# A hybrid decoder layer on eight cores: stick-breaking keys and values are projected inside the stick-breaking stage

## Chip, cores and metric

The kernel runs on all 8 cores of one Trainium2 chip; each core computes 256 of the 2048 output rows. The metric is device microseconds of the slowest core, from its first to its last instruction and what lies around them.

## What is computed

One layer: two groups of heads read the same normalised input, their outputs are mixed, and a feed-forward block follows. The part that the change touches:

```python
u = rmsnorm(h, attn_pre_norm[l])
q_g, k_g, v_g, a_g, b_g, z_g, q_s, k_s, v_s = jnp.split(u @ w_in[l], split_idx, axis=-1)
y_g = gated_deltanet(...)
y_s = stick_breaking(q_s, k_s, v_s, sb_norm_w[l])
...
# stick_breaking, 8 heads of 64, strictly causal:
zs = jnp.einsum("bhqd,bhkd->bhqk", q_blk, k) * scale
log_1m = jnp.where(mask, jax.nn.log_sigmoid(-zs), 0.0)
log_surv = lax.cumsum(log_1m, axis=3, reverse=True) - log_1m
att = jnp.exp(jnp.where(mask, jax.nn.log_sigmoid(zs) + log_surv, -jnp.inf))
return jnp.einsum("bhqk,bhkd->bhqd", att, v)
...
o = rmsnorm(o, norm_w)
```

So the weight of a key is its sigmoid times the product of (1 - sigmoid) over all later keys: a running product from the last key to the first, which the kernel does with VectorE's scan.

## The kernel before, in words

Each core takes the 2064 rows that end with its own 256 (two more rows in front of these, the halo, feed a convolution later). The rows are 17 row tiles: tile 0 has 16 rows, the others 128. Four stages follow one another, each with its own buffers and a barrier behind it: `project_in` (line 95), `delta_net`, `stick_breaking` (line 1210), `out_and_ffn`.

Precise matmuls are made of rounded ones: ScalarE rounds a tensor to its high part (fp32r), VectorE subtracts that for the low part, and TensorE adds hi x hi, hi x lo and lo x hi.

`project_in` normalises and transposes the input into u_hi and u_lo, which stay on chip, and then makes tiles of 128 projected channels. A long tile covers all 2064 rows in five blocks of columns (272, 512, 512, 384, 384), with 24 matmuls each (line 443: 8 parts of the contraction, 3 passes); a short one covers the last 264 rows alone (24 matmuls of 264). The order is the list TILES: 17 long tiles (4 stick-breaking keys, 4 gated keys, 4 gated values, 4 stick-breaking values, 1 of gates) with 12 short ones set between them. The first two long tiles (AHEAD) are worked on while the input still comes in. ScalarE evacuates each block (lines 281 and 283), rounds the weights of a tile three further on (`hi`, line 265), and does the SiLU of filtered tiles (line 289); VectorE splits weights (`lo`, line 359) and filters gated tiles with four taps (lines 418 and 421); SP's one queue loads weights and stores finished tiles (line 199). Every stick-breaking key and value tile goes to DRAM (1,032 KB each).

`stick_breaking` reads these back. It takes 17 items in order: each of 8 heads with each half of the 256 own rows, and one item for the halo rows of all heads. An item covers all its keys at once: scores in groups of 512 keys (two matmuls over 128 array rows, with the high and low keys stacked, lines 1653 and 1654), two sigmoids (lines 1534, 1535), one scan of up to 2064 elements (line 1613), the weights on GpSimd (line 1463), transposes on TensorE (line 1664), a copy on VectorE (line 1376), and products with the values (line 1677: 128 stationary columns, 64 moving). Values are first turned by transposes (line 1629). The halo item has its own scores (line 1640) and products (line 1688), with 16 stationary columns. `schedule` (an order written out by hand) lets scores run two items ahead.

In the file after it `out_and_ffn` (line 1725 on) begins by loading y_t and weights.

## Time and profile before

| what | us |
|---|---|
| runs of the kernel (3) | 1246.32, 1270.56, 1282.45; median 1270.56 |
| profiled execution, span of the slowest core | 1248.0 (all cores: 1221.9 to 1248.0) |
| TensorE busy in the span | 1084.8 (87%) |
| VectorE, ScalarE, GpSimd busy | 635.7, 485.7, 282.5 |
| input projection / gated stage / stick-breaking / output and feed-forward | about 0 to 460 / to 725 / to 984 / to 1248 |

The profiled execution's own time is its span, 1248.0 us on the slowest core. All times in rows are microseconds from the start of that span unless they are marked ns. PE is TensorE's matmul side, PEld its weight loads, DVE VectorE, ACT ScalarE, POOL GpSimd, SP the engine that issues DMAs; "L443" is line 443 of the kernel. A busy TensorE is not one at its peak: matmuls overlap, so their pace is read from start to start. PEclk is the clock that TensorE was granted, as a share of 2.4 GHz (0.50 is 1.2 GHz).

### The profile page before, as it was taken

To read this page: it belongs to the slowest core of one execution; us is meant where nothing else is said; L and a number is where in the kernel's file an instruction comes from. 1 tells how busy PE (TensorE), PEld (TensorE's weight loads), DVE (VectorE), ACT (ScalarE), POOL (GpSimd) and SP (SyncE) were. 2 spreads that over 40 slices of the span, in tenths; PEclk is the share of its full clock that TensorE was granted. 3 is DMA by queue.
4 is the path that set the end of the run, shared out by engine and by line. 5 is a ranking of instruction groups with operands and counts; after the bars stand their busy time and mean duration, and the time that the engine had idled before them with its cause. 6 is when DMAs were issued, how large, how long until landed. Compare 5 with 4: busy or idle time off the path is not lost. (4 is left out here: it accounts for less than half of the span.)

```text
span 1248.0 us, 17837 instructions; the slowest of 8 cores (1221.9 to 1248.0 us)
## 1 busy us (share of the span) xinstructions
PE 1084.8 (87%) x6898; PEld 976.8 (78%) x6898; DVE 635.7 (51%) x961; ACT 485.7 (39%) x1036; POOL 282.5 (23%) x377
## 2 busy tenths in 40 slices
PE   4999999999999977787899737988989388999996
PEld 4798999899998965567898626887576377999995
DVE  5543445433100002869693426767465437999742
ACT  5532222232231116543333235455221257666642
POOL 3100000000000007751211124244374003444300
PEclk9999999999999998887998957778859688999998
DMA  5451432244311017641111075432000462556561
GB/s 187 137 149 41 113 87 73 72 109 108 110 56 41 35 73 168 155 110 47 38 29 25 1 154 156 130 87 73 1 1 1 142 217 83 175 184 186 184 171 34
DMA packets 83171, 122.99 MB, mean 99 GB/s; under 512 B 36400, under 2 KB 61888, under 8 KB 79120
## 3 DMA queue, kind: packets, MB, share of 16 engines
q1 hardware_dynamic: 83088, 121.86, 35.6%
q8 instruction: 55, 0.90, 0.3%
q14 instruction: 28, 0.23, 0.1%
HBM read 97.78 MB, written 24.05 MB: 98 GB/s over the span
## 5 line engine op out<-in xcount | busy, mean ns | idle before, releaser
L443 PE MATMUL i_acc<-i_u_hi,i_w_hi 128*128 128x384 f32 (+3 forms) x776 | 267.7, 345 | 0.0
L443 PE MATMUL i_acc<-i_u_lo,i_w_hi 128*128 128x384 f32 (+3 forms) x776 | 267.6, 345 | 0.0
L443 PE MATMUL i_acc<-i_u_hi,i_w_lo 128*128 128x512 f32 (+3 forms) x736 | 252.4, 343 | 0.0
L443 PEld LDWEIGHTS i_acc<-i_u_hi,i_w_hi 128*128 128x128 f32 x776 | 147.4, 190 | 12.1 <-DVE i_u_lo L377 0.2
L443 PEld LDWEIGHTS i_acc<-i_u_lo,i_w_hi 128*128 128x128 f32 x776 | 147.3, 190 | 11.6
L443 PEld LDWEIGHTS i_acc<-i_u_hi,i_w_lo 128*128 128x128 f32 x736 | 140.2, 190 | 10.9
L359 DVE TENSOR_TENSOR i_w_lo<-i_w_raw,i_w_hi 128x1024 fp32r<-128x1024 f32 x26 | 31.9, 1226 | 206.8 <-ACT i_w_hi L265 206.8
L1917 DVE TENSOR_TENSOR f_w_lo<-f_w_raw,f_w_hi 128x1024 fp32r<-128x1024 f32 (+1 forms) x76 | 97.0, 1276 | 47.6 <-ACT f_w_hi L1842 47.4
L1677 PE MATMUL s_b_o<-s_v,s_a_t 128*128 128x64 f32 (+1 forms) x528 | 91.5, 326 | 17.7 <-DVE s_a_t L1376 17.6
L1677 PEld LDWEIGHTS s_b_o<-s_v,s_a_t 128*128 128x128 f32 (+1 forms) x528 | 86.5, 244 | 23.0 <-DVE s_a_t L1376 20.9
L1978 PE MATMUL f_b_acc<-f_u_lo,f_w_hi 128*128 128x258 f32 x352 | 100.2, 285 | 0.0
L1978 PE MATMUL f_b_acc<-f_u_hi,f_w_hi 128*128 128x258 f32 x352 | 100.0, 284 | 0.0
L1463 POOL TENSOR_TENSOR s_a_row<-s_a_row,s_c_row 128x512 f32<-128x512 f32 (+5 forms) x76 | 80.1, 1085 | 87.8 <-DVE s_c_row L1613 87.4
L1978 PE MATMUL f_b_acc<-f_u_hi,f_w_lo 128*128 128x258 f32 x352 | 99.6, 283 | 0.0
L1842 ACT CAST f_w_hi<-f_w_raw 128x1024 fp32r<-128x1024 f32 (+1 forms) x76 | 77.2, 1017 | 28.4 <-PE f_b_acc L1978 23.5
L283 ACT ACTIVATE i_out<-i_acc 128x512 f32<-128x512 f32 (+3 forms) x53 | 26.1, 497 | 153.2 <-PE i_acc L443 147.0
L1613 DVE TENSOR_TENSOR_SCAN s_c_row<-s_c_row,s_floor 128x1936 f32<-128x1936 f32 (+1 forms) x16 | 70.5, 4407 | 9.7 <-POOL s_floor_halo L1441 8.2
L1376 DVE COPY s_a_t<-s_b_t 128x512 f32<-128x512 f32 (+2 forms) x72 | 43.0, 609 | 51.4 <-PE s_b_t L1664 51.4
L1978 PEld LDWEIGHTS f_b_acc<-f_u_hi,f_w_lo 128*128 128x128 f32 x352 | 66.8, 190 | 0.0
L1978 PEld LDWEIGHTS f_b_acc<-f_u_hi,f_w_hi 128*128 128x128 f32 x352 | 66.7, 189 | 0.0
L1978 PEld LDWEIGHTS f_b_acc<-f_u_lo,f_w_hi 128*128 128x128 f32 x352 | 66.6, 189 | 0.0
L1534 ACT ACTIVATE s_c_row<-s_b_z 128x512 f32<-128x512 f32 (+4 forms) x76 | 43.3, 570 | 53.6 <-PE s_b_z L1640 26.8
(236 smaller groups left out, 2154.6 us busy)
## 6 DMA issues: line engine op xcount, KB each, us to landing
f_w_raw<-w_units SPq DMA_DIRECT2D x68, 512.0 KB, 4.0
proj<-i_out SPq DMA_DIRECT2D x16, 1032.0 KB, 5.7
i_w_raw<-w_in SPq DMA_DIRECT2D x29, 512.0 KB, 7.5
s_pair_raw<-proj SPq DMA_DIRECT2D x8, 1032.0 KB, 11.8
i_stage<-h SPq DMA_DIRECT2D x16, 512.0 KB, 4.4
g_chunk<-proj SPq DMA_DIRECT2D x16, 512.0 KB, 5.2
s_k_raw<-proj SPq DMA_DIRECT2D x14, 516.0 KB, 7.9
f_w_raw<-w_units SPq DMA_DIRECT2D x8, 384.0 KB, 4.1
```

The source lines that it names most:

```text
L283: nc.scalar.activation(out[:, s, off:off + w], acc[a % NB][:, 0:w], ACT.Silu if kind == "z" else ACT.Copy).then_inc(acc_used, 1)
L359: nc.vector.tensor_tensor(w_lo[:, s], w_raw[:, s], w_hi[:, s].bitcast(F32), ALU.subtract).then_inc(wl_ok, 1)
L443: last = nc.tensor.matmul(acc[a % NB][:, 0:w], wt[:, s, k], u[:, k, off:off + w], start=(j == 0), stop=(j == len(parts) - 1))
L1376: nc.vector.tensor_copy(to[:, skip:], bank("weights", e)[:, skip:t1 - t0, 0:n]).then_inc(ev_ok, 1)
L1463: nc.gpsimd.tensor_tensor(a_row[0:n, r, lo:hi], a_row[0:n, r, lo:hi], c_row[0:n, r, lo + 1:hi + 1], ALU.mult).then_inc(att_ok, 1)
L1534: nc.scalar.activation(c_row[0:n, r, lo:hi], z, ACT.Sigmoid, scale=-float(DH) ** -0.5)
L1613: nc.vector.tensor_tensor_scan(out=line, data0=line, data1=limit[:, ::-1], initial=1.0, op0=ALU.mult, op1=ALU.max).then_inc(scan_ok, 1)
L1677: last = nc.tensor.matmul(b_o[:, slot], a_t[0:w, (own_base[i] + j) % 3, t - t0], v[0:w, t, hd * DH:(hd + 1) * DH], start=(t == 0), stop=(t ...
L1842: nc.scalar.copy(w_hi[:, un % SPLIT, 0:n], w_raw[:, un % RAW, 0:n]).then_inc(wh_ok, 1)
L1917: nc.vector.tensor_tensor(w_lo[:, un % SPLIT, 0:n], w_raw[:, un % RAW, 0:n], w_hi[:, un % SPLIT, 0:n].bitcast(F32), ALU.subtract).then_inc ...
L1978: last = nc.tensor.matmul(result(r)[:, 0:n], w[:, s, k], right(k, v), start=(first and i == 0), stop=(final and i == len(parts) - 1))
```

## The change

The eight tiles of stick-breaking keys and values leave `project_in`. u_hi and u_lo are written to DRAM instead (`spill`, ten DMAs, 16.9 MB), and `stick_breaking` is rewritten: it goes through the keys in six blocks from the last to the first (256 columns, four times 384, 272), loads the block's u again, projects the block's values and keys (41 projections of 24 matmuls: 17 for values, one to a row tile and 512 wide; 24 for keys, one to a pair of heads and block), and works on 53 units. A unit is one pair of heads with one half of the own rows and one key block, or the halo rows with one key block. A unit's scores are three matmuls for each head, over the 64 array rows of that head; TensorE issues all of the first head's, then all of the second's. Products have the values as 64 stationary columns and 256 moving ones, first all of one head's, then the other's. What a later key block leaves of the stick is carried to the next (`carry`), and the outputs of key blocks are added on VectorE (`add`). The list EVENTS sets the one order of all engines: behind each projection about 1.4 units. The weights (8 units of 512 KB) come through two raw slots and stay on chip in halves.

The diff, cut to its core:

```diff
+KEY_BLOCKS = [(15, 17), (12, 15), (9, 12), (6, 9), (3, 6), (0, 3)]
+KEY_COLS = 3 * P
...
-LONG_TILES = ([("sb_k", 0), ("sb_k", 1)] + [("k", i) for i in range(GH)] + [("v", i) for i in range(GH)]
-              + [("sb_k", 2), ("ab", 0), ("sb_k", 3)] + [("sb_v", i) for i in range(4)])
+LONG_TILES = [("k", i) for i in range(GH)] + [("ab", 0)] + [("v", i) for i in range(GH)]
 SHORT = ("q", "z", "sb_q")
...
+TILES += SHORT_TILES[len(LONG_TILES) - 2:]
...
+            def spill(b, part):
+                off, w = IN_BLOCKS[b]
+                sp.wait_ge(ul_ok, 2 * BLOCK_TILES[b][1])
+                src = (u_hi, u_lo)[part][:, :, off:off + w]
+                sp.dma_start(u_d[part, :, :, off:off + w], src.bitcast(F32)).then_inc(u_out, 16)
...
                 if m != AB:
                     store(m)
+                if m < 2 * NB:
+                    spill(m // 2, m % 2)
...
+            silu(0)
...
+            dve.wait_ge(tr_ok, 2 * NT)
+            for m in range(AHEAD):
+                dve.wait_ge(acc_used, last_turn[m] + 1)
+                w, o = taps(m), result(m)
+                nc.vector.tensor_scalar(o, out[:, m], w[:, H:H + 1], None, ALU.mult).then_inc(tap_ok, 1)
...
-def stick_breaking(nc, proj, proj_q, norm_col_d, ident_d, strict_d, strict_halo_d, own_head_d, y_t):
+def stick_breaking(nc, u_d, proj_q, w_sb, norm_pair_d, ident_d, head_ones_d, strict_d, strict_halo_d, y_t):
...
+    EVENTS = []
+    credit, j = 0.0, 0
+    for i in range(len(PROJ)):
+        EVENTS.append(("proj", i))
+        credit = min(credit + 1.4, 2.0)
+        while j < NU and credit >= 1 and key_proj(j) < i:
+            EVENTS.append(("unit", j))
+            j, credit = j + 1, credit - 1
+    EVENTS += [("unit", k) for k in range(j, NU + 4)]
...
+            def load_w(n):
+                if n >= 2:
+                    sp.wait_ge(wl_ok, n - 1)
+                sp.dma_start(w_raw[:, n % 2], w_sb[n]).then_inc(w_in[n % 2], 16)
...
+            for n in range(4, W_UNITS):
+                load_w(n)
+            load_u(1)
...
+                pool.wait_ge(scan_ok, j + 1)
+                nc.gpsimd.tensor_tensor(a_row[0:n, r, 0:heads, 0:w], a_row[0:n, r, 0:heads, 0:w],
+                                        c_row[0:n, r, 0:heads, 1:w + 1], ALU.mult).then_inc(att_ok, 1)
...
+                nc.scalar.activation(c_row[0:n, r, 0:heads, 0:w], z[0:n, 0:heads, 0:w], ACT.Sigmoid, scale=-float(DH) ** -0.5)
+                nc.scalar.activation(a_row[0:n, r, 0:heads, 0:w], z[0:n, 0:heads, 0:w], ACT.Sigmoid,
+                                     scale=float(DH) ** -0.5).then_inc(sig_ok, 1)
...
+                for e in range(heads):
+                    line = c_row[0:n, r, e, 0:w + 1][:, ::-1]
+                    last = nc.vector.tensor_tensor_scan(out=line, data0=line, data1=limit[:, ::-1], initial=1.0,
+                                                        op0=ALU.mult, op1=ALU.max)
...
+            def project(i):
+                kind, b, n = PROJ[i]
+                s, a = b % 2, acc[i % 2]
+                if i >= 2:
+                    pe.wait_ge(taken_ok, i - 1)
...
+                    for x, (lt, rt) in enumerate(((0, 0), (0, 1), (1, 0))):
+                        last = nc.tensor.matmul(to, left[lt], right[rt], start=(k == 0 and x == 0),
+                                                stop=(k == KT - 1 and x == 2))
...
+            def scores(j):
...
+                if j:
+                    pe.wait_ge(sig_ok, j)
...
+                    for e in range(2):
+                        for n, (left, right) in enumerate(((q_hi, k_hi), (q_lo, k_hi), (q_hi, k_lo))):
+                            dims = slice(e * DH, (e + 1) * DH)
+                            last = nc.tensor.matmul(z[:, e, 0:w], left[dims, p, f * P:(f + 1) * P], right[dims, p, 0:w],
+                                                    start=(n == 0), stop=(n == 2))
...
+            def turn(j):
...
+                        last = nc.tensor.transpose(turned[0:rows, e, x * P:x * P + n], a_row[0:n, r, e, c0:c0 + rows],
+                                                   ident[0:n, 0:n])
...
+            def gather(j):
...
+                    for e in range(2):
+                        for x, qs, first, final in steps:
+                            rows, h = ROWS_OF[tiles[x]][1], 2 * p + e
+                            last = nc.tensor.matmul(to[e * DH:(e + 1) * DH, qs],
+                                                    v[0:rows, b % 2 * TILES_IN + x, h * DH:(h + 1) * DH],
+                                                    a_t[0:rows, g % 2, e, x, qs], start=first, stop=final)
...
+            for kind, n in EVENTS:
+                if kind == "proj":
+                    project(n)
+                    continue
...
+                if n < NU:
+                    scores(n)
+                if 0 <= n - 2 < NU:
+                    turn(n - 2)
+                if 0 <= n - 3 < NU:
+                    gather(n - 3)
...
+            for p in range(PAIRS):
+                pe.wait_ge(sq_ok, p + 1)
+                nc.tensor.matmul(sums[p], head_ones[:], sq[:, p], start=True, stop=True).then_inc(sum_ok, 1)
```

## Rows read from the trace of the kernel before

**Rows 1.** Windows by stage: each engine's busy us (instructions), PEclk, DMA share, GB/s.

```profile
0.00:460.50 460.50, 439.92 (x2458) 400.72 (x2458) 151.02 (x130) 132.28 (x216) 19.58 (x44) 0.99 0.32 92
...
725.00:984.00 259.00, 207.07 (x1098) 167.53 (x1098) 152.63 (x165) 102.05 (x224) 107.58 (x103) 0.76 0.29 73
```

**Rows 2.** The same view, three short stretches of the stick-breaking stage.

```profile
788.00:798.00 10.00, 8.83 (x71) 7.89 (x69) 7.99 (x9) 7.02 (x18) 4.83 (x6) 1.00 0.88 273
...
866.90:869.90 3.00, 0.00 (x1) 0.00 (x0) 3.00 (x4) 1.99 (x6) 0.52 (x1) 0.98 0.00 0
...
870.00:878.00 8.00, 8.00 (x39) 7.88 (x39) 2.58 (x5) 0.00 (x0) 3.84 (x5) 0.50 0.00 0
```

**Rows 3.** Timeline of ScalarE, end of the input projection: start, us, instruction, idle before.

```profile
437.86 0.49 ACT L283 ACTIVATE i_out<-i_acc 128x384 f32<-128x384 f32 x1 [3.73 <-PE i_acc L443]
440.95 0.40 ACT L283 ACTIVATE i_out<-i_acc 128x272 f32<-128x272 f32 x1 [2.60 <-PE i_acc L443]
446.44 0.60 ACT L283 ACTIVATE i_out<-i_acc 128x512 f32<-128x512 f32 x1 [5.09 <-PE i_acc L443]
...
456.22 0.49 ACT L283 ACTIVATE i_out<-i_acc 128x384 f32<-128x384 f32 x1 [3.62 <-PE i_acc L443]
460.45 0.49 ACT L283 ACTIVATE i_out<-i_acc 128x384 f32<-128x384 f32 x1 [3.73 <-PE i_acc L443]
```

**Rows 4.** Groups by line and shape, input projection: busy us, mean ns, idle.

```profile
L421 DVE SCALAR_TENSOR_TENSOR i_out<-i_stage,i_conv_w,i_out 128x2064 f32<-128x2064 f32 x24 | 56.9, 2369 | 0.8
...
L359 DVE TENSOR_TENSOR i_w_lo<-i_w_raw,i_w_hi 128x1024 fp32r<-128x1024 f32 x26 | 31.9, 1226 | 206.8 <-ACT i_w_hi L265 206.8
...
L265 ACT CAST i_w_hi<-i_w_raw 128x1024 fp32r<-128x1024 f32 x29 | 30.2, 1041 | 0.0
...
L289 ACT ACTIVATE i_out<-i_out 128x2064 f32<-128x2064 f32 x8 | 15.4, 1931 | 61.0 <-DVE i_out L421 61.0
...
L418 DVE TENSOR_SCALAR i_out<-i_stage,i_conv_w 128x2064 f32<-128x2064 f32 x8 | 10.3, 1289 | 0.0
```

**Rows 5.** DMA issues by line: count, KB each, median us to landing.

```profile
i_w_raw<-w_in SPq DMA_DIRECT2D x29, 512.0 KB, 7.5
```

**Rows 6.** Timeline of TensorE near the end of the stick-breaking stage.

```profile
966.22 1.24 PE L1677 MATMUL s_b_o<-s_v,s_a_t 16*128 16x64 f32 x8
967.30 0.61 PE L1664 MATMUL s_b_t<-s_ident,s_a_row 128*128 128x128 f32 x4
967.75 1.00 PE L1677 MATMUL s_b_o<-s_v,s_a_t 128*128 128x64 f32 x8
968.59 0.61 PE L1664 MATMUL s_b_t<-s_ident,s_a_row 128*128 128x128 f32 x4
```

**Rows 7.** Timeline of TensorE, scores of the halo item.

```profile
892.46 6.19 PE L1640 MATMUL s_b_z<-s_pair_raw,s_q_halo 128*16 128x512 f32 x16
```

**Rows 8.** Timeline of TensorE in the gated stage, 64 stationary columns.

```profile
691.55 1.15 PE L1137 MATMUL g_b_u<-g_u,g_y 128*64 128x64 f32 x16
```

**Rows 9.** Groups by line and shape, stick-breaking stage.

```profile
L1463 POOL TENSOR_TENSOR s_a_row<-s_a_row,s_c_row 128x512 f32<-128x512 f32 x40 | 51.0, 1299 | 0.0
...
L1613 DVE TENSOR_TENSOR_SCAN s_c_row<-s_c_row,s_floor 128x2064 f32<-128x2064 f32 x8 | 37.0, 4625 | 1.4 <-ACT s_a_row L1535 1.2
...
L1376 DVE COPY s_a_t<-s_b_t 128x512 f32<-128x512 f32 x48 | 32.9, 686 | 44.2 <-PE s_b_t L1664 44.1
...
L1535 ACT ACTIVATE s_a_row<-s_b_z 128x512 f32<-128x512 f32 x48 | 30.6, 637 | 0.0
```

**Rows 10.** Timeline at the start of the stick-breaking stage.

```profile
725.24 1.09 SPq L1389 DMA_DIRECT2D s_q_raw<-proj_q  x2
...
733.54 0.70 PE L1653 MATMUL s_b_z<-s_k_st,s_q_hi 128*128 128x400 f32 x1 [17.44 <-DVE s_k_st L1546]
```

**Rows 11.** Timeline at the end of the stick-breaking stage.

```profile
971.34 0.59 ACT L1521 COPY s_o<-s_b_o 128x512 f32<-128x512 f32 x1 [10.70 <-PE s_b_o L1677]
...
983.95 0.37 SPq L1788 DMA_DIRECT2D f_y_raw<-y_t  x1
```

More of the change, by code:

```diff
@@ L180, in project_in, with result @@
                 behind[after[n * len(after) // len(shares)]].append(share)
+        def result(m):
+            return stage[:, m, H:] if m < AHEAD else out[:, m % 2, 0:width(m)]
         @block.sync
         def _(sp):
+            def spill(b, part):
[3 more added lines that the diff above has]
+                sp.dma_start(u_d[part, :, :, off:off + w], src.bitcast(F32)).then_inc(u_out, 16)
             def load_w(m):
@@ L1474, in _ @@
+            for kind, j in EVENTS:
+                if kind == "unit" and j < NU:
+                    stick(j)
+                    weights(j)
         @block.scalar
         def _(act):
-            def split(hd, piece):
-                cols = slice(piece * PIECE, (piece + 1) * PIECE)
-                if piece == 0:
-                    act.wait_ge(qk_in[hd % 2], 64 * (hd // 2) + (64 if hd % 2 else 32))
-                    if hd >= 2:
-                        act.wait_ge(z_ok, own_base[ITEMS.index((hd - 1, 0))])
-                    nc.scalar.copy(q_hi[:, hd % 2], q_raw[:, hd % 2])
-                if hd == 0:
-                    act.wait_ge(first_in[piece], 32)
-                nc.scalar.copy(k_st[:, hd % 2, cols], k_raw[:, hd % 2, cols]).then_inc(hi_ok, 1)
@@ new lines, in _ @@
+            for n in range(5):
+                hi(n)
+            act.wait_ge(q_in, 16)
+            nc.scalar.copy(q_hi[:], q_raw[:, :, HALO:]).then_inc(qh_ok, 1)
+            for kind, n in EVENTS:
+                if (kind, n) == ("unit", 2):
+                    act.wait_ge(halo_q_in, 16 * SBH)
+                    nc.scalar.copy(qh_hi[:, :, 0:HR], qh_raw[:]).then_inc(qh_ok, 1)
+                if kind == "proj":
+                    take(n)
+                    hi(5 + n)
+                elif n < NU:
+                    sigmoids(n)
@@ new lines, in _ @@
+            act.wait_ge(added_ok, len(SUMS))
+            act.wait_ge(carry_ok, NU)
+            act.wait_ge(att_ok, NU)
+            for p in range(PAIRS):
+                nc.scalar.activation(sq[:, p], o[:, p], ACT.Square).then_inc(sq_ok, 1)
+            for p in range(PAIRS):
+                act.wait_ge(sum_ok, p + 1)
+                nc.scalar.activation(ln[:, p], sums[p], ACT.Ln, scale=1.0 / DH, bias=eps[:]).then_inc(ln_ok, 1)
+            act.wait_ge(ln_ok, PAIRS)
+            act.wait_ge(t_ok, NU)
@@ L1657, in transposes @@
-            def transposes(i, j):
-                e, n, r = base[i] + j, rows(i), i % SLOTS
-                pe.wait_ge(att_ok, e + 1)
-                wait_bank(pe, "weights", e)
-                t0, t1 = groups[i][j]
-                for t in range(t0, t1):
-                    r0, w = KT_ROWS[t]
-                    last = nc.tensor.transpose(bank("weights", e)[0:w, t - t0, 0:n], a_row[0:n, r, r0:r0 + w],
-                                               ident[0:n, 0:n])
-                last.then_inc(t_ok, 1)
@@ L1668, in product @@
-            def product(i, j):
-                (hd, _), slot = ITEMS[i], own[i] % O_HALF
-                pe.wait_ge(ev_ok, base[i] + j + 1)
-                if j == 0 and own[i] == O_HALF:
-                    pe.wait_ge(o_ok, 1)
-                t0, t1 = groups[i][j]
-                for t in range(t0, t1):
-                    w = KT_ROWS[t][1]
-                    last = nc.tensor.matmul(b_o[:, slot], a_t[0:w, (own_base[i] + j) % 3, t - t0],
-                                            v[0:w, t, hd * DH:(hd + 1) * DH], start=(t == 0), stop=(t == key_tiles(i) - 1))
-                last.then_inc(av_ok, 1)
@@ L1681, in halo_product @@
-            def halo_product():
-                n = key_tiles(HALO_ITEM)
-                pe.wait_ge(ev_ok, base[HALO_ITEM + 1])
-                wait_bank(pe, "halo_av", 0)
-                for t in range(n):
-                    w = KT_ROWS[t][1]
-                    last = nc.tensor.matmul(flat(bank("halo_av", 0))[0:HR], a_t_halo[0:w, t], v[0:w, t],
-                                            start=(t == 0), stop=(t == n - 1))
-                last.then_inc(avh_ok, 1)
-            behind = []
@@ new lines, in turn @@
+            def turn(j):
+                b, p, f = UNITS[j]
+                r = j % ROW_SLOTS
+                n, heads = (HR, 1) if p == HALO_UNIT else (P, 2)
+                pe.wait_ge(att_ok, j + 1)
+                if j:
+                    pe.wait_ge(ev_ok, j)
+                for e in range(heads):
+                    for x, t in enumerate(tiles_of(b)[0:n_tiles(j)]):
+                        rows, c0 = ROWS_OF[t][1], off(b, t)
+                        last = nc.tensor.transpose(turned[0:rows, e, x * P:x * P + n], a_row[0:n, r, e, c0:c0 + rows],
+                                                   ident[0:n, 0:n])
+                last.then_inc(t_ok, 1)
```

760 lines of the change are left out of this document (362 added, 398 removed).

## Prediction

> **What bounds the kernel now.** I read the stages first, as stretches of one view with busy time and granted clock [rows 1]. In the input projection TensorE is busy for 439.9 of 460.5 us at clock 0.99: that stage lasts as long as its matmuls. In the stick-breaking stage (725 to 984) TensorE is busy for 207 of 259 us at clock 0.76, VectorE for 153, GpSimd for 108, ScalarE for 102: nothing is full. So the change carries matmuls from a stage where each costs its full time into one where TensorE has gaps and a low clock; the question is how much of the 180 us of moved work those gaps take up.
>
> Next I read why the clock is low there [rows 2]. From 788 to 798 the engine was fed and had 1.00. It then stood still from 866.9 to 869.9, and had 0.50 over the whole of 870 to 878 although it was busy throughout. A gap of three microseconds is therefore dear: what comes after it runs at 1.2 GHz.
>
> **Taken out of the input projection.** Eight long tiles leave (four of stick-breaking keys, four of values). ScalarE's evacuations of the last long tile show the pace [rows 3]: one tile is 460.45 - 437.86 = 22.59 us; a block 512 wide takes 5.49, 384 wide 4.23, 272 wide 3.09, for 24 matmuls each. 8 x 22.59 = 180.7 us go, all of it on the path.
>
> **Its new end.** Five short tiles now follow one another behind the last gated value tile. A short tile is 24 matmuls 264 wide, 3.0 us. Let T be the end of that value tile's matmuls. VectorE splits one weight (to T + 2.8), then filters: 1.29 + 3 x 2.37 = 8.4 us [rows 4], to T + 11.2. ScalarE, in order, waits there for the SiLU (1.93, T + 13.1) before it can round the next weights (1.04) and VectorE split them (1.23): T + 15.4. TensorE has finished three short tiles at T + 9 and waits 6.4 us. The last weights are issued behind the store that waited for the same SiLU; with 7.5 us to land [rows 5] they are split at T + 22.9, 1.5 us late. Together 8 us (0 if the waits hid, 15 with a clock of 0.50 behind them). The smaller last store I count at nothing, as I do the filtering of the first two tiles: ScalarE waits about 10 us for it, but TensorE has a whole 22.6 us tile to do before it wants a bank back. The ten spills of u (16.9 MB) stand in SP's one queue between weight loads that are issued at least two tiles ahead; if that cover fails, see rival three. So this stage changes by -180.7 + 8 = -172.7 us.
>
> **The new stick-breaking stage: TensorE's list.** I price its instructions at full clock.
> Projection: 17 value tiles at 5.49, 16 key tiles 384 wide at 4.23, four at 3.09, four 256 wide at 2.91 (the 272 scaled): 93.3 + 91.7 = 185 us.
> Scores: three matmuls for each head instead of two stacked ones. At 4.23/24 = 0.176 for 384 columns, 0.129 for 272 and 0.12 or less for the first block, 48 units of six are 45.5 us; the five halo units (12 matmuls each, over the same widths) 10.
> Transposes: four take 967.75 - 967.30 = 0.45 [rows 6]; 279 of them 31.4 us.
> Products with values: float32, two instructions each. The halo scores show such a stream [rows 7]: 16 instructions, 448 columns on average, 6.19 us, or 0.387; for 256 columns 0.221. 120 products twice 0.221, and 24 of half the width in the first block: 58.3 us. The halo's 120 are only two columns wide; 16 instructions with 64 stationary columns took 1.15 us [rows 8]: 240 x 0.072 = 17.3.
> Four final sums: 1.8. The list is 349 us.
>
> Changes of shape: a run of eight products that began with a 16-row form took 967.30 - 966.22 = 1.08, the usual run 968.59 - 967.75 = 0.84 [rows 6]. The 0.24 is the nearest price for going from full-array work to half-array work and back. 53 score runs and 29 product runs do so: 82 x 0.24 = 20 us (0 to 40).
>
> At the scores a rule speaks on the order. The rows show matmuls on the same array rows one behind the other, 0.176 apart; the new scores of one head all lie on the same half of the rows, so I count them one by one. The Trainium skill (TensorE: Matmul & The Clock Gate, Part 3: Packing small matmuls) says that matmuls in different row or column groups run at the same time; with one head issued after the other only the last of the first head and the first of the second could pair. By the row the list stays 349 us, by the rule it would be 332 (rival one). No row here has such a pair.
>
> **What lies around the list.** Nothing else is full: for a block of nine units TensorE needs 3 x 5.49 + 4 x 4.23 = 33.4 for projections and 30.3 for units. VectorE's scans (4625/2064 = 2.24 ns per element, so 0.86 for 385), copies and low parts come to some 28 us, ScalarE to 24, GpSimd (1299/512 = 2.54 ns per element, 1.95 for 768) to some 20 [rows 9]. The loop that carries the stick from unit to unit (two scans 1.7, weights 1.95, small copies 0.5) is 4.2 us against 7.1 of TensorE's. These lie beside TensorE. On the path are:
> - Start. The first matmul came 8.3 us after the first DMA issue before [rows 10]. Now weights pass through two raw slots: landing 7.5, rounding 1.04, split 1.23, so a pair of units per 9.8 us. The eight are ready at 10 + 3 x 9.8 = 39, and the first block ends 3 us later, at 42. The second block of u, 3.1 MB, is issued only behind the last weights; at the 273 GB/s of 788 to 798 [rows 2] it takes 11 us: ready at 47. Bounds 36 to 52.
> - The list without the first block (27.4 us of it): 322. Shape changes: 20.
> - Where two units follow one another with no product between, the second's scores wait for ScalarE to empty the only score buffer: about 1 us a block, 5 in all (0 to 10).
> - The tail: the last six units have no projection beside them, and run at the loop's pace of 3.3 a unit: 5 us over the list. Behind the last (halo) scores come sigmoids, scan, weights, transposes, copy, the tiny products and the addition, 9 us; then squares, sums, logarithm, exponential, scaling, store and change of stage, 13.5 us. Before, 984.0 - 971.3 = 12.6 us lay behind the last product [rows 11].
> - Clock: no gap over 2.6 us is planned once u is there, so 1.00, except behind the halo's tiny products and in the tail: 8 us (0 to 50).
>
> Sum: 47 + 322 + 20 + 5 + 14 + 13.5 + 8 = 429.5 against 259: +170.5. With -172.7 the whole changes by -2 us: 1248.0 - 2 = 1246. The gated stage and the last one keep their work. The profiled execution (1248.0) stands at the low end of the three runs shown (1246.3 to 1282.5, median 1270.6); the forecast is on its scale, and a change under 2%, 25 us, is about what a measurement of this kernel can't tell from none.
>
> **Rivals.**
> One, faster: the halves of the array do pair at the border of the two heads, shape changes cost nothing and the weights come as early as the lower bound. One score matmul in six (7.6 us) and one product in six (9.4) are hidden, 20 and 8 more go: 1246 - 45 = 1201. For it: the 0.24 comes from one odd form. Against it: nothing here shows two halves at once. The Trainium skill's rule on groups named above is its mechanism.
> Two, slower: the granted clock. What decides is whether waits in the units leave TensorE still for some 2.6 us or more between projections; then the units run as this stage does now, at 0.76. The units are 349 - 185 = 164 us; 164 x (1/0.76 - 1) = 52, less the 8 counted: 1290. For it: the stage's clock today, and transposes that keep 0.50 for eight busy microseconds. Against it: a dense projection of 4 to 5.5 us stands before almost every unit.
> Three, slower: the spills hold up the weight loads. 16.9 MB at 273 GB/s are 62 us in one queue; half of it not hidden is 31: 1277. Against it: loads have two tiles of lead.
> That the work doesn't move at all is excluded by the tile list: the eight tiles are gone from it.
>
> **How the numbers follow.** Forecast 1246 (1223 to 1273 for itself): chance 0.42. Rival one 0.26, two 0.27, three 0.05. Faster by over 2%: 0.22 from rival one and 0.06 from a forecast that overpaid: 0.28. Slower: 0.23 from two, 0.03 from three, 0.04 from an underpaid forecast: 0.30. Within 2%: 0.42. Range: from rival one's 1201 to a little beyond rival two: 1200 to 1300.
>
> **What would show it.** In the new profile: the first window ends near 288; the stick-breaking one is some 430 long, with TensorE the waited-for engine in its middle; projections hold 5.5 and 4.2 us; eight products' worth of half-array runs show 0.24 at each border; its clock lies above 0.95. A clock near 0.8 there is rival two. Scores of the second head that start while the first's last still runs are rival one. The forecast is wrong if the middle waits for GpSimd or VectorE, or if weights come late outside the two places named.

## The result and the profile after

The changed kernel takes 1199.3 us (median of 4 runs, 1197.0 to 1203.3); the kernel before, run beside it, takes 1246.3 to 1282.5 (median of 4 runs 1258.8). In some executions of any of these kernels one half or both halves of the chip have a lower granted clock and the time is some per cent longer; the medians in this document count such executions, the ratios leave them out. The ratio is 0.9603, 95% interval 0.9562 to 0.9644: faster by 4%. I had forecast 1246 us, within 2%; 1199.3 lies just below my range of 1200 to 1300. The later runs were made on chips (0, 8 and 10) where the kernel before takes 1236 to 1238 us, so their ratios to it are compared, not their times.

Windows by stage of the kernel after (core 0, the slowest), columns as in [rows 1]; the last line is the middle of the stick-breaking stage:

```profile
0.00:292.00 292.00, 261.69 (x1498) 238.32 (x1498) 141.22 (x122) 106.43 (x169) 19.32 (x44) 0.97 0.54 162
292.00:542.70 250.70, 204.66 (x1518) 181.36 (x1518) 152.60 (x428) 106.06 (x367) 92.71 (x175) 0.88 0.34 74
542.70:916.40 373.70, 338.94 (x2147) 273.40 (x2147) 157.53 (x230) 106.42 (x173) 96.82 (x178) 0.93 0.20 61
916.40:1195.30 278.90, 248.35 (x1824) 241.76 (x1824) 173.25 (x238) 145.24 (x230) 50.83 (x57) 0.83 0.48 152
...
600.00:890.00 290.00, 284.74 (x1869) 230.42 (x1868) 134.60 (x195) 82.34 (x133) 86.29 (x151) 1.00 0.10 30
```

The reader is to see three things. The input projection now ends at 292.0 (290.4 to 297.3 on the eight cores), counted to the next stage's first DMA; counted so, it ended at 463.5 to 466.1 before: about my -172.7 us. The stick-breaking stage is 373.7 us long where I had 429.5. In its middle TensorE is busy for 284.7 of 290 us at clock 1.00, where the old stage had 207 of 259 at 0.76. From 600 to 870 the list of waits has a single entry for TensorE's matmuls, 3.5 us:

```profile
PE s_z L1691 <- ACT s_a_row L1508: 3.5, 5, 0.9
```

So the mechanism that I had (TensorE binds, the clock comes back) is there, and the sum is 56 us too long. TensorE's timeline of one pair's products and one unit's scores (core 0) shows where; each line is a run of instructions alike, with its start, its length and their number:

```profile
659.27 2.00 PE L1737 MATMUL s_b_o<-s_a_t,s_v 128*64 128x256 f32 x12
661.20 0.50 PE L1668 MATMUL s_acc<-s_w_hi,s_u 128*128 128x512 f32 x1
...
666.87 0.45 PE L1691 MATMUL s_z<-s_k_hi,s_q_hi 64*128 64x384 f32 x2
667.15 0.34 PE L1691 MATMUL s_z<-s_k_hi,s_q_lo 64*128 64x384 f32 x2
667.33 0.34 PE L1691 MATMUL s_z<-s_k_lo,s_q_hi 64*128 64x384 f32 x2
667.60 0.88 PE L1705 MATMUL s_turned<-s_ident,s_a_row 128*128 128x128 f32 x6
```

A unit issues three matmuls of one head (high and low parts of queries and keys: high with high, low with high, high with low) and then the same three of the other, yet the trace has them as three groups of two: their records start at 666.874 and 666.884, 667.154 and .170, 667.329 and .339. Both heads run side by side from the first matmul to the last. From the scores' start to that of the transposes it is 0.73 us; I had priced 6 x 0.176 + 0.24 = 1.30. The twelve product records (six float32 products, two records each) take 1.93 us from their start to the projection's (I had 2.65 + 0.24 = 2.89): the first head's start at 659.275, .542, .758, and with its third, at 659.764, the second head's chain begins, then they alternate.

With one start-to-start reading for every run of matmuls, a middle key block (blocks start at 641.6, 700.3 and 759.0) comes to 58.7 us:

| part of a middle block, us | priced | measured |
|---|---|---|
| 7 projections | 33.4 | 34.4 |
| 8 units' scores, with change of shape | 10.4 | 5.8 |
| transposes | 5.7 | 7.1 |
| 4 pairs' products, with change of shape | 11.6 | 7.7 |
| halo scores | 2.1 | 2.1 |
| halo products (48 records) | 3.5 | 1.6 |
| waits | 1.0 | in the above |
| sum | 67.7 | 58.7 |

### The profile page after: what moved, and what is told of

It reads as the page before. It is cut to its first block and busy times, and to the rows that moved or that the text cites. A ratio compares the mean times of both kernels' runs of the same rounds, so it can differ in the third digit from the quotient of the medians.

```text
span 1195.3 us, 18210 instructions; the slowest of 8 cores (1174.0 to 1195.3 us)
## 1 busy us (share of the span) xinstructions
PE 1053.6 (88%) x6987; PEld 934.8 (78%) x6987; DVE 624.6 (52%) x1018; ACT 464.2 (39%) x938; POOL 259.7 (22%) x453
## 5 line engine op out<-in xcount | busy, mean ns | idle before, releaser
L476 PE MATMUL i_acc<-i_u_hi,i_w_hi 128*128 128x512 f32 (+3 forms) x456 | 156.7, 344 | 7.6 <-DVE i_w_lo L381 7.6
L476 PE MATMUL i_acc<-i_u_lo,i_w_hi 128*128 128x512 f32 (+3 forms) x456 | 155.6, 342 | 0.0
L476 PE MATMUL i_acc<-i_u_hi,i_w_lo 128*128 128x384 f32 (+3 forms) x416 | 140.9, 339 | 0.0
L1462 POOL TENSOR_TENSOR s_a_row<-s_a_row,s_c_row 128x768 f32<-128x768 f32 (+5 forms) x53 | 73.6, 1389 | 194.3 <-DVE s_c_row L1567 194.3
L1668 PE MATMUL s_acc<-s_w_hi,s_u 128*128 128x512 f32 x272 | 93.1, 413 | 20.3 <-DMA s_u<-u_d 18.5
L476 PEld LDWEIGHTS i_acc<-i_u_hi,i_w_hi 128*128 128x128 f32 x456 | 87.8, 193 | 14.6 <-DVE i_w_lo L381 8.0
L1668 PE MATMUL s_acc<-s_u,s_w_hi 128*128 128x384 f32 (+2 forms) x384 | 90.9, 323 | 0.0
L1876 ACT CAST f_w_hi<-f_w_raw 128x1024 fp32r<-128x1024 f32 (+1 forms) x76 | 77.1, 1016 | 33.5 <-PE f_b_acc L2012 27.7
L476 PEld LDWEIGHTS i_acc<-i_u_hi,i_w_lo 128*128 128x128 f32 x416 | 80.5, 194 | 5.5
L1567 DVE TENSOR_TENSOR_SCAN s_c_row<-s_c_row,s_floor 128x385 f32<-128x385 f32 (+2 forms) x84 | 71.9, 895 | 10.1 <-POOL s_c_row L1449 9.3
L1668 PEld LDWEIGHTS s_acc<-s_u,s_w_hi 128*128 128x128 f32 x384 | 65.3, 188 | 3.5 <-issue 3.2
```

Of the source, the lines that this page charges most:

```text
L476: last = nc.tensor.matmul(acc[a % NB][:, 0:w], wt[:, s, k], u[:, k, off:off + w], start=(j == 0), stop=(j == len(parts) - 1))
L1462: nc.gpsimd.tensor_tensor(a_row[0:n, r, 0:heads, 0:w], a_row[0:n, r, 0:heads, 0:w], c_row[0:n, r, 0:heads, 1:w + 1], ALU.mult).then_inc(at ...
L1567: last = nc.vector.tensor_tensor_scan(out=line, data0=line, data1=limit[:, ::-1], initial=1.0, op0=ALU.mult, op1=ALU.max)
L1668: last = nc.tensor.matmul(to, left[lt], right[rt], start=(k == 0 and x == 0), stop=(k == KT - 1 and x == 2))
L1876: nc.scalar.copy(w_hi[:, un % SPLIT, 0:n], w_raw[:, un % RAW, 0:n]).then_inc(wh_ok, 1)
```

## Experiments

All diffs are against the kernel after the change. Stage lengths are medians over the eight cores, from a stage's first DMA issue to the next one's.

| kernel | us, median | ratio to before (95%) | projection | stick-breaking |
|---|---|---|---|---|
| before, again | 1238.0 | 1.0001 (0.998 to 1.002) | 464.9 | 243.5 |
| after, again | 1186.6 | 0.9608 (0.9585 to 0.9631) | 291.1 | 371.8 |
| same rows | 1210.3 | 0.9769 (0.9725 to 0.9813) | 291.8 | 396.3 |
| all columns | 1196.4 | 0.9644 (0.9610 to 0.9678) | 292.4 | 380.6 |
| heads in turn | 1171.7 | 0.9472 (0.9419 to 0.9525) | 292.1 | 357.9 |
| one by one | 1253.3 | 1.0120 (1.0082 to 1.0159) | 292.5 | 436.2 |
| six per head | 1220.8 (one run) | | 292.2 | 407.7 |
| thin projection | 1068.9 (one run) | | 291.9 | 252.2 |
| double spill | 1201.6 | 0.9727 (0.9707 to 0.9747) | 307.5 | 368.2 |
| tuned | 1174.3 | 0.9501 (0.9480 to 0.9523) | 301.1 | 354.6 |
| first block and tail | 1165.9 | 0.9411 (0.9370 to 0.9452) | 287.6 | 355.9 |

The runs are from three chips. A stage that an edit leaves as it was still differs a little between profiles: the stick-breaking stage of the double spill, 368.2, is the same work as the repeat's 371.8. Differences of 3 or 4 us in that stage show nothing.

**Is it the halves? The scores on the same rows.**

```diff
-    last = nc.tensor.matmul(z[:, e, 0:w], left[dims, p, f * P:(f + 1) * P], right[dims, p, 0:w],
+    last = nc.tensor.matmul(z[:, e, 0:w], left[0:DH, p, f * P:(f + 1) * P], right[0:DH, p, 0:w],
```

> Leaves out the second head's own scores: both heads of a pair read the first head's 64 rows of queries and keys, so that the two chains of three score matmuls have the same rows of the array; count, columns and order of the matmuls stay. Theory A (the second head's matmuls run beside the first head's over their whole length, although all of the first head's are issued ahead of them): a unit's scores go from 0.73 us to the 1.06 us of six matmuls one by one, 0.33 us more, eight times per full key block, about 14 us over the stage, 1213 us in all. Rival B (only the last matmul of one head and the first of the other overlap, as my prediction's rival one had it): about 0.15 us per unit, 7 to 8 us, 1207 us. Rival C (my sum was too long by its change of tile shape, not by the halves): no change, 1199 us, and 0.73 us per unit as before.

The timeline of TensorE (core 4) has six single matmuls 0.17 apart (the first takes 0.28):

```profile
700.00 0.44 PE L1691 MATMUL s_z<-s_k_hi,s_q_hi 64*128 64x384 f32 x1
700.28 0.33 PE L1691 MATMUL s_z<-s_k_hi,s_q_lo 64*128 64x384 f32 x1
700.46 0.33 PE L1691 MATMUL s_z<-s_k_lo,s_q_hi 64*128 64x384 f32 x1
700.63 0.33 PE L1691 MATMUL s_z<-s_k_hi,s_q_hi 64*128 64x384 f32 x1
700.80 0.33 PE L1691 MATMUL s_z<-s_k_hi,s_q_lo 64*128 64x384 f32 x1
700.97 0.34 PE L1691 MATMUL s_z<-s_k_lo,s_q_hi 64*128 64x384 f32 x1
```

A unit goes from 0.73 to 1.24 us, the stage grows by 24.5 us, the kernel by 0.0161 of 1238 = 20 us. Same instructions, same order; only the rows of the second head differ (the array's rows and the partitions that the operands come from, which this run can't tell apart). That is theory A, and more than its 14 us: I had subtracted a paired figure with its change of shape from an unpaired one without. What pairing hides is three whole matmuls, 3 x 0.17 = 0.51 a unit, 48 times.

**The same for the products.**

```diff
-    last = nc.tensor.matmul(to[e * DH:(e + 1) * DH, qs],
-                            v[0:rows, b % 2 * TILES_IN + x, h * DH:(h + 1) * DH],
+    last = nc.tensor.matmul(to[:, qs],
+                            v[0:rows, b % 2 * TILES_IN + x, p * P:(p + 1) * P],
```

> Leaves out the second head's place in the sum: each product of attention weights and values has all 128 columns of the pair's values in place of its head's 64, and the second head overwrites the first head's; count, moving columns and order of the matmuls stay. Theory A (side by side over the whole length): a pair's products go from about 1.85 us to the 2.65 us of twelve matmuls one by one, 0.8 us more, four times per full key block, about 18 us over the stage, 1217 us in all. Rival B (only at the border of the heads): one matmul's 0.2 to 0.25 us per pair, 6 to 9 us, 1207 us. Rival C (the halves save nothing): no change or a gain of up to 0.24 us per pair, as the tile shape no longer changes, 1193 to 1199 us.

```profile
708.39 2.76 PE L1737 MATMUL s_b_o<-s_a_t,s_v 128*128 128x256 f32 x12
```

From the start of this run (core 4) to the next instruction it is 2.69 us, and 10.0 for the four of a block against 7.7. The stage grows by 8.8 us, the time by 0.0036 of 1238 = 4.5 us: less than theory A's 18, because the issued order pairs the products only in part (below) and perhaps because full-width products are spared changes of shape: three of the block's four, with a full-array projection behind them, take 2.40 to 2.51 us, and the one with half-array scores behind it 2.69. The two intervals of the ratios overlap, so it is the stage and the row that tell: rival C falls, but in size this run alone would not tell A from B.

**Does the order matter? The heads in turn.**

```diff
-    for e in range(2):
-        for n, (left, right) in enumerate(((q_hi, k_hi), (q_lo, k_hi), (q_hi, k_lo))):
+    for n, (left, right) in enumerate(((q_hi, k_hi), (q_lo, k_hi), (q_hi, k_lo))):
+        for e in range(2):
...
-    for e in range(2):
-        for x, qs, first, final in steps:
+    for x, qs, first, final in steps:
+        for e in range(2):
```

> Issues the heads' matmuls in turn (first head, second head, first head, ...) in the scores and in the products; nothing else. Theory A (the engine pairs them whatever the order, but the second head's stream starts late in the products, 0.49 us after the first's in the one that I read): scores unchanged at 0.73 us per unit, products 1.85 to about 1.4 us per pair, 10 to 12 us off the stage, 1188 us. Rival D (the order decides, and issue by head costs most of the pairing): scores to about 0.55 and products to 1.3 us, 20 us or more off, 1175 us or below. Rival B (only the border overlaps as issued): a border at every matmul, so about half of the 104 us of scores and products goes, 1155 us.

Timeline of TensorE (core 4), scores, products, and the products of the last key block:

```profile
706.01 0.34 PE L1691 MATMUL s_z<-s_k_hi,s_q_lo 64*128 64x384 f32 x2
706.19 0.34 PE L1691 MATMUL s_z<-s_k_lo,s_q_hi 64*128 64x384 f32 x2
...
707.26 1.52 PE L1737 MATMUL s_b_o<-s_a_t,s_v 128*64 128x256 f32 x12
...
872.46 1.66 PE L1737 MATMUL s_b_o<-s_a_t,s_v 16*64 16x256 f32 x12
```

The scores keep their 0.72 to 0.73 us; the products fall from 1.93 to 1.45 us from their start to the next instruction, records now in pairs 0.007 us apart. Exactly theory A in the middle blocks (58.7 to 56.8 us). The last block, whose first tile has 16 rows, gives more than I expected; the kernel after (core 0) has there

```profile
879.67 3.23 PE L1737 MATMUL s_b_o<-s_a_t,s_v 16*64 16x256 f32 x12
```

Altogether 13.9 us come off the stage and 0.0136 of 1238 = 17 us off the time, a little more than the 10 to 12 of theory A; rival D's faster scores don't show.

**My count, made true: one head after the other.**

```diff
+    if e == 0 and n == 2:
+        last.then_inc(half_z, 1)
+        pe.wait_ge(half_z, HALF_Z.index(j) + 1)
...
+    if e == 0:
+        last.then_inc(half_o, 1)
+        pe.wait_ge(half_o, g + 1)
```

> The second head's first matmul waits for the end of the first head's last one, in the scores of every unit and in the products of every pair; nothing is left out. Theory A: both losses together, 0.33 us for each of about 43 units and 0.8 us for each of about 22 pairs, 32 us, and for each of these 65 waits the time from the end of a matmul to the start of the next across a semaphore, which no row of mine shows, up to 0.2 us: 32 to 45 us in all, 1231 to 1245 us, which is where my prediction stood (1246). Rivals B and C: 16 us or less and the waits, 1205 to 1225 us.

```profile
701.09 0.33 PE L1693 MATMUL s_z<-s_k_hi,s_q_lo 64*128 64x384 f32 x1
701.26 0.33 PE L1693 MATMUL s_z<-s_k_lo,s_q_hi 64*128 64x384 f32 x1
701.65 0.44 PE L1693 MATMUL s_z<-s_k_hi,s_q_hi 64*128 64x384 f32 x1
```

The stage is 436.2 us long, near my 429.5, and the ratio 1.012. It is 64 us above the repeat, more than the 32 to 45 that I expected, as pairing is worth 40 (below) and not 32, and the waits cost more than the 0.2 us I allowed. Each costs 0.33 us in the scores (core 4): a unit takes 1.57 here and 1.24 on the same rows (the start of the next matmul comes 0.39 behind the last one's where it was 0.17 without the wait, and the first one in a head is 0.11 longer). In the products the same wait fits: a pair takes 3.01 us, which less 0.33 is the 2.69 of all columns. There are 48 such units and 24 pairs, 24 us, so by my estimate a stage with one head after the other would be about 412 us without the waits: 40 of the 58 us between my 429.5 and the 371.8 of the repeat are pairing. That 436.2 lies so near 429.5 is chance, as it holds these 24 us of waits.

**How far does the engine look ahead? Six matmuls per head.** In the products the second head starts 0.49 us late, in the scores 0.01.

```diff
-    for n, (left, right) in enumerate(((q_hi, k_hi), (q_lo, k_hi), (q_hi, k_lo))):
+    for n, (left, right) in enumerate(((q_hi, k_hi), (q_lo, k_hi), (q_hi, k_lo)) * 2):
...
-                            start=(n == 0), stop=(n == 2))
+                            start=(n == 0), stop=(n == 5))
```

> Doubles the scores (each head's three matmuls twice, first all six of one head, then all six of the other), so that the second head's first matmul stands behind six in place of three; the sums come out doubled. In the products as issued, the second head's first starts 0.49 us behind the first head's, which is two instructions of 0.22 to 0.25 us of the six ahead of it; in the scores, with three ahead, 0.01 us. Theory A with a limit (a matmul for the free half starts when about four others stand ahead of it): the second head starts two matmuls late, 0.3 to 0.35 us behind the first, and a unit takes 1.45 to 1.55 us. Rival F (no such limit, the late start of the products has another cause): 0.01 us behind, 1.2 us per unit. Rival B (only the border): 1.9 us behind and 2.0 us per unit.

Timeline of TensorE, core 4; x2 is a pair:

```profile
691.96 0.44 PE L1691 MATMUL s_z<-s_k_hi,s_q_hi 64*128 64x384 f32 x1
692.24 0.33 PE L1691 MATMUL s_z<-s_k_hi,s_q_lo 64*128 64x384 f32 x1
692.41 0.33 PE L1691 MATMUL s_z<-s_k_lo,s_q_hi 64*128 64x384 f32 x1
692.42 0.49 PE L1691 MATMUL s_z<-s_k_hi,s_q_hi 64*128 64x384 f32 x2
692.71 0.38 PE L1691 MATMUL s_z<-s_k_hi,s_q_lo 64*128 64x384 f32 x2
692.87 0.39 PE L1691 MATMUL s_z<-s_k_lo,s_q_hi 64*128 64x384 f32 x2
693.04 0.34 PE L1691 MATMUL s_z<-s_k_hi,s_q_hi 64*128 64x384 f32 x1
```

The second head's first matmul starts with the first head's third, 0.46 us behind its first, and a unit takes 1.70 us where I had 1.45 to 1.55 (13.6 for eight). There is a limit, as theory A with a limit has it, but its number was one off: in both chains of six, these scores and the products as issued, the second head began when three of the first head's were still to start. What sets the limit, these runs don't show. Rivals F and B fall (0.01 and 1.9 us behind).

**Does TensorE bind the stage? A thin projection.**

```diff
-    for k in range(KT):
+    for k in range(1):
```

> Leaves out seven of the eight contraction parts of every projection of keys and values in the stick-breaking stage (three matmuls each in place of 24): 7/8 of their 185 us, 162 us of TensorE's list; all waits, evacuations, loads and units stay. Theory A (TensorE binds the middle of the stage, so the moved work pays its full price there until the units' own loop takes over): the stage falls from about 370 us to between 240 and 280, at a granted clock near the 0.76 that the stage had before, since the units then wait for each other again; total 1080 to 1110 us. Rival E (the projections lie in gaps of the units, and the stage lasts as long as its loop of scores, sigmoids, scan and weights): the stage stays above 340 us, total above 1160.

Windows of core 4, the stage and three of its blocks:

```profile
547.20:804.70 257.50, 184.63 (x1286) 129.95 (x1286) 155.04 (x230) 105.88 (x173) 95.58 (x178) 0.83 0.29 88
625.00:724.00 99.00, 87.09 (x678) 61.95 (x676) 76.09 (x104) 48.67 (x74) 48.85 (x82) 1.00 0.28 87
```

Of 162 us taken out of the list 120 leave the stage, and of 30.1 in a middle block 25.3 (58.7 to 33.4). The gaps of the units hide a quarter of the projections over the stage and a sixth in its middle: theory A. The stage, 252.2 us, lies in the 240 to 280 that I expected; the total is 11 us under, because I had counted from the first profile's 1199 and the kernel after takes 1186.6 on this chip. What I had wrong is the clock: 0.83 over the stage and 1.00 in its middle, not 0.76. So the units in their new form keep TensorE busy for 87 of 99 us, at full clock, with an eighth of the projections between them.

**Rival three: double spill.**

```diff
     sp.dma_start(u_d[part, :, :, off:off + w], src.bitcast(F32)).then_inc(u_out, 16)
+    sp.dma_start(u_more[part, :, :, off:off + w], src.bitcast(F32)).then_inc(u_out, 16)
```

> Stores each spilled part of u a second time, to a second DRAM tensor: 16.9 MB more in the queue of the weight loads; nothing left out. Theory A (the spills are hidden behind weight loads that are issued two tiles ahead): first stage within 3 us of its 292 to 294, total as the kernel after the change. Rival three of the prediction (spills hold up weight loads): with twice the bytes at least the 31 us that it named for half of one spill's time.

Neither number: the first stage grows by 16 us, to 307.5. TensorE waits no longer for split weights (7.2 us on core 3, 7.7 in the repeat). ScalarE's timeline and TensorE's list of waits (core 3) show what is held:

```profile
166.39 0.40 ACT L303 ACTIVATE i_out<-i_acc 128x272 f32<-128x272 f32 x1 [17.88 <-DMA proj<-i_out]
...
PE i_acc L477 <- ACT i_out L303: 14.6, 1, 14.6
```

A tile's store stands behind the spills; the evacuation into the same buffer waits for it. In the kernel after, repeated (core 3 too), the same evacuation already waits, and TensorE does not:

```profile
151.67 0.40 ACT L302 ACTIVATE i_out<-i_acc 128x272 f32<-128x272 f32 x1 [3.34 <-DMA proj<-i_out]
```

17.88 - 14.6 = 3.3: TensorE has work for the first 3.3 us of such a wait. With one spill the wait is 3.34 (3.2 to 3.7 on all cores): it is hidden, and its cover is used up to the last.

**The kernel after, once more; the kernel before, once more.** Both unaltered.

> The kernel after the change once more, unaltered, as a base for its companions, and for the last stage, which took 270 to 279 us in its first profile against 260 to 265 before and in four other kernels with the same code there. If the longer stage-to-stage pressure of the change causes that, it shows again: 270 us or more at a granted clock of 0.83 to 0.90. If it belonged to that execution or its chip: 260 to 265 us. The stick-breaking stage 362 to 374 us and its middle key blocks 58.7 us either way.

> The kernel before, unaltered, profiled beside its companions: its stages on the chip that runs them. If the gated stage's 246 to 256 us after the change against 255 to 261 before is the change's doing, it shows 255 to 261 here; if it is the first profile's, 246 to 256. The last stage 260 to 265, the stick-breaking stage 242 to 259, the projection 463 to 466. Ratio 1.00.

The stick-breaking and the last stage of the repeat (core 0), and the same two of the kernel before (core 0):

```profile
544.70:916.90 372.20, 333.35 (x2147) 269.00 (x2147) 157.62 (x230) 106.30 (x173) 96.66 (x178) 0.95 0.20 61
916.90:1178.80 261.90, 233.07 (x1824) 225.78 (x1824) 178.47 (x238) 145.15 (x230) 63.24 (x57) 0.94 0.53 162
```

```profile
719.60:965.20 245.60, 195.98 (x1098) 157.84 (x1098) 151.39 (x165) 102.31 (x224) 107.41 (x102) 0.79 0.29 77
965.20:1226.10 260.90, 233.27 (x1824) 226.02 (x1824) 178.72 (x238) 145.31 (x230) 63.44 (x57) 0.94 0.51 163
```

The last stage is 262 and 261 us at 0.94: the 279 us at 0.83 of the first profile are not the change's. The gated stage, whose work stays the same, took 259.2 us before and 250.6 after on the slowest cores of the first two profiles; here it is 253.9 and 251.5, so most of those 8.6 us were not the change's either. Between these two profiles the change is -172.5 us in the projection, -2.4, +126.6 in stick-breaking and +1.0 in the last stage: -47.3, beside 0.0392 of 1236 = 48 us in the timed runs.

**Towards a better version.** First three edits at once, on top of the heads in turn:

```diff
+                if n == 5:
+                    load_u(1, parts=(0,))
-            load_u(1)
+            load_u(1, parts=(1,))
...
-                if (kind, n) == ("unit", 2):
+                if (kind, n) == ("unit", 8):
                     act.wait_ge(halo_q_in, 16 * SBH)
...
-    TILES += [tile] + SHORT_TILES[n:n + 1]
+    first = (0, 2, 3, 5, 6, 8, 9, 12)[n:n + 2]
+    TILES += [tile] + SHORT_TILES[first[0]:first[1]]
```

> Heads issued in turn, and three waits shortened: the second block of u is loaded in two halves, the first ahead of the last two weights; the rounding of the halo's queries, which now holds the third unit's sigmoids until eight small loads land, comes at the ninth unit; and three short tiles in place of five follow the last gated value tile in the input projection, the other two standing earlier. Expected from the order of the heads: 11 to 12 us off the stick-breaking stage (58.7 to 56.8 us per middle block). From the first block: 7 to 10 us (the idle time ahead of the halo's rounding was 5.9 us, and the second block's first projection started 8 us after the last key projection of the first ended). From the input projection: 8 to 12 us (short tiles waited up to 15 us there). Sum 26 to 34 us: 0.930 to 0.940 of the kernel before. Against it: if the first block is held by DMA bytes alone, its part is 0 to 3 us, and if short tiles between long ones wait for banks, the last part is 0: then 0.945.

It misses what I expected (0.930 to 0.940, or 0.945) and gains nothing over the heads in turn alone (0.9501 beside 0.9472, intervals overlapping). Its stick-breaking stage is 3.3 us shorter (I had 7 to 10), which is no more than such stages differ, but the first stage is 9 us longer. TensorE's list of waits (core 3) names the evacuation of the double spill again:

```profile
PE i_acc L476 <- ACT i_out L302: 6.8, 1, 6.8
```

With two short tiles in a row between the spills, the same evacuation waits 9.9 us for its store (core 3), of which 3 are covered; whether the added store or the shifted spills make the difference was not tried.

Then the first two edits stay, the old order of tiles comes back, and the end of the stage is mended otherwise:

```diff
             def step(m):
                 kind, s = TILES[m][0], m % 2
+                if m > LAST_LONG:
+                    hi(m + WS)
...
-                hi(m + WS)
+                if m <= LAST_LONG:
+                    hi(m + WS)
...
-                if m + WS + AHEAD < NM:
+                if m + WS + AHEAD < NM and m != LAST_LONG + 1:
                     load_w(m + WS + AHEAD)
+                if m == LAST_LONG and m + 1 + WS + AHEAD < NM:
+                    load_w(m + 1 + WS + AHEAD)
```

> The heads issued in turn, the two edits of the first block (second block of u in two halves, halo's rounding at the ninth unit), and the old order of short tiles; at the input projection's end the weights of the last short tiles are rounded ahead of the evacuations and of the SiLU that hold them now, and the very last weights are loaded ahead of the store that waits for that SiLU. Expected: stick-breaking stage 353 to 356 us as in the tuned kernel before it, first stage 287 to 289 against 292 (the tail from the last gated value tile's matmuls to the next stage 26 us in place of 30.8); 0.940 to 0.944 of the kernel before. If the tail is held by the store of the last value tile and not by weights, the first stage stays at 292 and the ratio at 0.945.

The two stages take 287.6 and 355.9 us and the ratio is 0.9411: as expected, and 2% below the changed kernel (0.9608 on the repeat). It is clear of the first three edits (0.9501); against the heads in turn alone (0.9472) the intervals overlap, and only the first stage, 287.6 where the later runs that leave it unaltered have 291 to 293, tells them apart.

## Why the prediction was wrong

**The step that failed** is "I count them one by one" for the scores, and with it the products. No row of the trace before had two heads on different halves of the array, and I took the spacing of matmuls on the same rows as the price of all: 1.30 us for a unit's scores and 2.89 for a pair's products, which took 0.73 and 1.93. The rule that I had weighed, that different row or column groups run at the same time, held; I then limited it to the border of the two heads, since one head was issued whole ahead of the other. Rival one, 1201 us, gives nearly the measured time, but by another sum, so that is luck: it hides one matmul in six, drops the 20 us of shape changes and 8 of weights, where the runs show three of six scores hidden and six tenths of what pairing can give in the products ((2.69 - 1.93) / (2.69 - 1.45) = 0.61).

What the difference is made of, in the first profile: over the stage the scores were priced at 57 (45.5 and 48 changes of shape) and took 33.5, the products 64 and 48.6, the halo's products 18.5 and 13.9, together 43 of 56. The other 13, the allowance of 8 for the clock among them, stay open. So does the price of a change of shape, for which I paid 0.24 us: heads in turn leave 1.45 - 6 x 0.216 = 0.15 us for a run of products (0.216 is the spacing of its records), while with all columns the same twelve records take 2.40 us ahead of a full-array projection and 2.69 ahead of half-array scores.

**What held.** -172.7 us in the projection: -172.5 between the two repeats (core 0). Its end goes as I had it: ScalarE, in order, waits for the last filter and then for the store,

```profile
272.54 1.92 ACT L307 ACTIVATE i_out<-i_out 128x2064 f32<-128x2064 f32 x1 [7.77 <-DVE i_out L454]
274.37 1.03 ACT L284 CAST i_w_hi<-i_w_raw 128x1024 fp32r<-128x1024 f32 x1
280.00 0.39 ACT L302 ACTIVATE i_out<-i_acc 128x264 f32<-128x264 f32 x1 [4.60 <-DMA proj<-i_out]
```

and TensorE 7.6 us for split weights, where I had 8. The 4.60 us for the value tile's store I had not named; rounding ahead of it and of the SiLU, with the last weights loaded earlier, took 3.5 us off the stage. Rival two fell: clock 1.00 in the middle. (The 2.6 us that I gave there as the gap to fear is no border: the trace before (core 5) has a gap of 2.60 us that ends at 822.2 with 0.50 behind it, but 0.50 stands behind gaps of 2.1 and 1.9 us, at 774.5 and 904.2, too.) Rival three has no place with one spill, but the queue that it named has no cover to spare.

**What was right in size by another cause.** The first block takes 50.6 us (542.7 to 593.3) where I had 47 for weights and u. TensorE did not wait for the second block of u, at which my 47 ended. Its longest wait after the first matmul was 4.02 us for the third unit's sigmoids, and these stood behind the eight small loads of the halo's queries, last in the queue, which ScalarE awaited ahead of them:

```profile
590.67 0.24 ACT L1518 CAST s_qh_hi<-s_qh_raw 128x64 fp32r<-128x64 f32 x1 [6.39 <-DMA s_qh_raw<-proj_q]
...
591.62 0.59 PE L1691 MATMUL s_z<-s_k_hi,s_q_hi 64*128 64x256 f32 x2 [4.02 <-ACT s_a_row L1508]
```

I had these DMAs nowhere in my sum; that it came out within 4 us is luck. With that wait and half of u moved, the stage was only 2 to 3 us shorter than with the heads in turn alone, which is no more than such stages differ: in that block of the last kernel (core 7) TensorE waits for split weights (3.3 us, 1.8 before) and split keys (1.6) instead.

**Where the gain comes from.** 181 us of projection leave a full stage, 185 enter one that had 50 us of TensorE idle in 245.6 and a clock of 0.79. The thin projection shows what they cost there: 162 us of them add 120 to the stage, and the other 42 go into time in which TensorE otherwise stands or has a lower clock. The clock of 1.00 in the middle is not their doing alone, as the thin run has it too; and the new scores, although there are six of them, cost little more than three one by one would.

## What to carry to other kernels

Price matmuls that use different halves of the array's rows or columns in pairs, even where one chain is issued behind the other, and look how long the chains are: three were paired whole, six only from the third on. Issue the two chains in turn; it won 1.4% here. And when bytes are added to a queue, ask not only which loads stand behind them but which stores, and who waits for the buffers that these empty.

## What the runs showed of the hardware that I had not expected

In these traces TensorE starts matmuls out of the order in which the kernel issues them. In the run with six per head (core 4) the records of a later unit start at 762.341 (the first head's third), 762.347 (the second head's first) and 762.516 (the first head's fourth, 0.175 behind its third as always, though issued three places ahead of the second head's first); with heads on the same rows nothing of the kind happens. The Trainium skill (TensorE: Matmul & The Clock Gate, Part 3: Packing small matmuls) says both that matmuls in different groups of the array run concurrently and that matmuls start and end strictly in order. The first agrees with these runs, the second doesn't: the measurement decides.

A granted clock that differed with the same code. These are the same microsecond of core 0 and of core 4 in the last stage of the first profile after the change, with TensorE busy throughout on all eight cores, and a longer stretch of core 0 in the repeat:

```profile
1010.00:1011.00 1.00, 1.00 (x10) 1.00 (x9) 1.00 (x1) 0.92 (x2) 0.56 (x1) 0.81 0.77 307
...
1010.00:1011.00 1.00, 1.00 (x11) 1.00 (x10) 1.00 (x2) 1.00 (x2) 0.00 (x0) 1.00 0.57 213
```

```profile
1010.00:1020.00 10.00, 10.00 (x85) 10.00 (x84) 9.65 (x15) 5.77 (x10) 4.83 (x4) 1.00 0.58 173
```

Cores 0 to 3 have 0.81 there, cores 4 to 7 have 1.00; from 1060 to 1061 all eight have 0.81, and in the repeat all eight 1.00. So in this profile 0.81 was granted to all four cores of a die at once; it lies between the engine's two levels, 0.50 and 1.00 of 2.4 GHz. The Trainium skill (TensorE: Matmul & The Clock Gate, Part 1: The HAM clock gate, warning on the peak-current limiter) gives 13/16 as what a die gets when three or more of its cores run dense matmuls. The value agrees, 0.8125; but in the repeat eight cores, with TensorE as busy, had 1.00 in both of these microseconds. In all four runs of the first comparison the mean clock of the changed kernel's cores was 0.905 to 0.931, in the four of the repeat 0.929 to 0.949. Why the first profile is limited in this stage, which took 264 us in the profile before the change, stays open; in the repeats the stage costs the same before and after.
